# A quarter of the last stage's expert sums moved from TensorE to VectorE

## What was changed

One number in SHARES: the share of slots that DVE folds in the stage "last", up to the last 28 slots.

```
-SHARES = {..., "pscore": 1.0, "last": 0.0, "last_end": 0.5}
+SHARES = {..., "pscore": 1.0, "last": 0.25, "last_end": 0.5}
```

More of the change, by code:

```diff
@@ L2871 @@
              {"ssd": 16, "ssmout": 6, "ssmst": 4, "qkv": 8, "attn0": 30, "attn1": 34, "mix": 40, "norm2": 6, "pscore": 45, "route": 37})
-SHARES = {"tokproj": 1.0, "ssd": 0.3, "attn0": 0.35, "attn1": 0.35, "mix": 0.8, "norm2": 0.5, "pscore": 1.0, "last": 0.0, "last_end": 0.5}
+SHARES = {"tokproj": 1.0, "ssd": 0.3, "attn0": 0.35, "attn1": 0.35, "mix": 0.8, "norm2": 0.5, "pscore": 1.0, "last": 0.25, "last_end": 0.5}
 def spans(E, order, dots, sums):
```

## The program it belongs to

```
def one(xb):                                     # a block of 128 tokens
    ...                                          # choose eidx (token, head, k) and the gates g
    act = gelu(einsum('thkd,td->thk', u[eidx], xb))
    return einsum('thk,thkd->td', g * act, v[eidx])
x = x + peer_ffn(rms_norm(x, norm2_g), ...)
```

## The kernel as it stood

| | us |
|---|---|
| median of three runs | 5837.87 |
| lowest, highest | 5829.23, 5845.77 |
| the profiled execution's own time | 5845.77 |
| its span, first to last instruction | 5844.0 |

### Its profile

One profiled execution on the slowest core, in us unless ns is written; L12 is line 12 of the kernel. 1 busy time (PEld: TensorE's weight loads), 2 busy tenths in 40 slices (PEclk: granted clock), 3 DMA queues, 4 the chain that ended last, 5 costly groups with the idle time before them and its releaser, 6 DMA issues. The chain is left out here.

```text
span 5844.0 us, 49577 instructions
## 1 busy us (share of the span) xinstructions
PE 4216.6 (72%) x15792; PEld 2571.0 (44%) x15792; DVE 3574.1 (61%) x7745; ACT 1179.5 (20%) x2949; POOL 2505.9 (43%) x2215
## 2 busy tenths in 40 slices
PE   6955982468667897369777777586677798637777
PEld 5334872453333675153334666273343386312222
DVE  4055537766668546675677767785667754854443
ACT  2042320111322211020332212111142201101111
POOL 0000010246545444345555434236655543377776
PEclk9965995789788998689888989788888899879999
DMA  4311740469777889489888976468877798599999
GB/s 133 115 58 45 249 141 1 160 217 330 253 258 255 296 300 311 159 275 361 311 294 312 371 268 236 157 210 290 289 261 261 252 351 282 180 355 407 406 381 373
DMA packets 579370, 1484.63 MB, mean 254 GB/s; under 512 B 60088, under 2 KB 251160, under 8 KB 572600
## 3 DMA queue, kind: packets, MB, share of 16 engines
q0 software_dynamic: 307200, 1115.82, 52.9%
q1 hardware_dynamic: 258952, 331.39, 16.9%
q10 hardware_dynamic: 12960, 34.26, 1.5%
HBM read 1435.37 MB, written 45.93 MB: 253 GB/s over the span
## 5 line engine op out<-in xcount | busy, mean ns | idle before, releaser
L2640 PE MATMUL duo<-vring,diag 128*128 128x512 f32 x2772 | 1427.8, 653 | 519.7 <-ACT diag L2621 200.3
L2526 POOL DMA_INDIRECT uring<-in_peer_u,eidx x1024 | 1206.9, 1179 | 1196.5 <-DVE uring L2558 724.0
L2593 POOL DMA_INDIRECT vring<-in_peer_v,eidx x1024 | 1120.3, 1094 | 1141.2 <-PE duo L2640 558.9
L2558 DVE SCALAR_TENSOR_TENSOR uring<-uring,xr 128x1024 f32<-128x1024 f32 x1040 | 1259.1, 1222 | 484.0 <-DMA uring<-in_peer_u,eidx 441.9
L2640 PEld LDWEIGHTS duo<-vring,diag 128*128 128x128 f32 x2772 | 524.0, 204 | 1280.0 <-issue 873.5
L637 PE MATMUL duo<-wt,xT 128*128 128x512 f32 (+3 forms) x1440 | 610.9, 584 | 89.7 <-DMA wt<-in_w_in 88.8
L2673 DVE SCALAR_TENSOR_TENSOR x_tok<-vring,wt,x_tok 128x1024 f32<-128x1024 f32 x347 | 448.5, 1293 | 157.7 <-DMA vring<-in_peer_v,eidx 138.7
L2621 ACT ACTIVATE diag<-ident,wt 128x128 f32<-128x128 f32 x677 | 258.7, 397 | 989.2 <-PE duo L2640 861.1
L637 PEld LDWEIGHTS duo<-wt,xT 128*128 128x128 f32 (+1 forms) x1440 | 243.6, 180 | 446.7 <-issue 353.2
L492 PE MATMUL duo<-xT,wx 128*128 128x264 f32 (+1 forms) x1536 | 376.7, 409 | 38.3 <-DMA wx<-in_w_in 38.1
L492 PEld LDWEIGHTS duo<-xT,wx 128*128 128x128 f32 x1536 | 311.2, 205 | 93.4 <-DMA wx<-in_w_in 38.5
(11 more groups left out here) (462 smaller groups left out, 5077.8 us busy)
## 6 DMA issues: line engine op xcount, KB each, us to landing
wt<-in_w_in SPq DMA_DIRECT2D x32, 2048.0 KB, 14.1
wx<-in_w_in SPq DMA_DIRECT2D x48, 1024.0 KB, 7.5
wm<-in_w_in SPq DMA_DIRECT2D x32, 1024.0 KB, 14.1
wm<-in_w_branch_a SPq DMA_DIRECT2D x32, 1024.0 KB, 10.6
wq<-in_peer_wq SPq DMA_DIRECT2D x32, 1024.0 KB, 9.0
tokm<-tout ACTq DMA_DIRECT2D x64, 256.0 KB, 5.3
eb<-decays SPq DMA_DIRECT2D x32, 512.0 KB, 6.0
s_h<-in_state_ssm SPq DMA_DIRECT2D x16, 1024.0 KB, 9.0
```

Of the source, the lines that this page charges most:

```text
L2526: pool.indirect_dma_start(out=E.rings.urows[K % E.ur], out_offset=None, in_=table, in_offset=bass.IndirectOffsetOnAxis(ap=E.tiles[q][3][:, ...
L2558: dve.scalar_tensor_tensor(row, row, 1.0, G.xr[:, q % 2, :], ALU.mult, ALU.mult, accum_out=G.pre[:, q % 2, j:j + 1]).then_inc(G.dotted, 1)
L2593: pool.indirect_dma_start(out=E.rings.vrows[K % E.vr], out_offset=None, in_=table, in_offset=bass.IndirectOffsetOnAxis(ap=E.tiles[q][3][:, ...
L2640: mm = pe.matmul(G.bank[6 + c][0:m, :], G.diag[:, R % DR, 0:m], E.rings.vrows[K % E.vr][:, c * BANK:(c + 1) * BANK], start=first, stop=las ...
```

## On the chip

Run time went up by 1.5%.

| | before | after |
|---|---|---|
| median of four runs, us | 5839.93 | 5930.25 |
| lowest, highest | 5829.23, 5845.77 | 5915.26, 5935.11 |
| profiled execution's own time | 5845.77 | 5921.76 |
| its span | 5844.0 | 5920.0 |

The ratio is 1.0152, with a 95% interval of 1.0129 to 1.0176, so +75 to +103 us. By the medians the change costs 90 us, by the two profiled executions 76 us. The forecast was +64.

The account below looks back on a forecast made before the run. POOL's gathers, nearly tied with DMA and lengthened by two-input DVE instructions, were taken to set the pace. The middle's 517 + 74 + 31 = 622 us against 557 gave +65, the tail -1: 5838 + 64 = 5902 us, range 5862 to 5958.

Parts of the forecast that it names:

- POOL's step is the pace, and two-input instructions lengthen it: Last half: POOL needs 1.24 us per unhindered gather, DMA 1.28; DVE instructions with two SBUF inputs hold gathers up.
- The fold's wait makes a run of a fold and two dots: On DVE, each fold waits for its v row, then fold, dot and dot run back to back, about 3.6 us.
- Where fold and v gather stand: The fold's v gather lies about 1.4 u gathers behind that of the dot ahead, so DVE idles about one pair longer.
- Price of a run, 1.46 us: POOL's loss per fold with two dots behind it, the middle of 1.16 and 1.76 us; 51 folds cost 74 us.
- The middle's sum: From 5205 to 5762 us: 517 + 74 + 31 = 622 us for 417 gathers, against 557, so +65.
- The price of a run of two, 0.6 us on average: POOL's loss when only one dot follows a fold; the low end used it: 592 us, +35.
- The signs that it named: From 5205 us: mean gather 1.19 us, DMA share about 0.9, issue to landing near 6 us, PE waiting mostly for v.
- The tail, -1 us: After the last u gather: six more folds cost POOL +2 us, six shorter holdups by PE save 3 us.
- Worth nothing: PE's work taken away: Taking 57 slots, 98 us of matmuls, from PE and their diagonals from ACT gains nothing in the middle.
- The DMA cover rival: DMA still paces and the folds fit into DVE's idle time: 0 to +15 us, chance 0.10.
- the faster one: PE delays the rings, so relieving it shortens middle and tail: -30 us, 5808 us, chance 0.05.
- The much slower one: POOL misses gaps more often or PE's granted clock falls: +106 to +165 us, 5944 to 6003, chance 0.15.

Follow-up runs that it names:

- the late folds: The changed kernel with each fold of the last half placed three v slots later on DVE: 5837.31 us, ratio 1.0012.

## Review

### Why the prediction came out as it did

It had the sign, and the time lies in the range. The size was low: +64 for +90 by the medians and +76 by the profiled pair. By its steps:

- **POOL's step is the pace, and two-input instructions lengthen it.** Held. The excess of the gathers grew by 72 us, and with PSUM operands it is nil.
- **The fold's wait makes a run of a fold and two dots.** The wait held, and it turned out to be needed: without it the same instructions cost nothing. The two dots held for 29 of 52 folds only. Behind 16 there were four, which the prediction had named as a sign that its sum is wrong.
- **Where fold and v gather stand.** Near: DVE waits 223.9 us ahead of 52 folds, 4.3 each. A pair more than a dot's wait before (1.25 us) would be 3.8. The longer wait fits the runs with more than two dots.
- **Price of a run, 1.46 us.** Held for the run that it meant. With each gather's excess over 0.94 us counted to the run beside which it asked, 28 runs of a fold and two dots cost 1.51 us each, and 81 at the share 0.5 cost 1.46. The 16 with four dots cost 2.25. 70 lone dots cost 0.27 each, for the 0.26 of the sum.
- **The middle's sum.** 622 us for 417 gathers is 1.492 each; measured 635 for 419, 1.515. The 0.023 us are 10 us. The terms are further off than their sum: the runs cost some 90 us for the 74, because a third had four dots, and only 70 dots were left alone instead of 119, 19 us for the 31. The two misses stem from the same long runs and cancel in part. POOL's idle time is the third: 133.3 us for 419, 0.318 and not 0.30, 8 us, 5.9 of them in the one wait.
- **The price of a run of two, 0.6 us on average, failed.** This is the step behind the low end, +35. It assumed that a gather asks anywhere in an instruction. Behind a wait it was less: 0.25 us for a fold and one dot (six cases at both shares), 0.35 for two dots behind a PSUM fold (28 cases). Without a wait it was next to nothing: a dot and a late fold cost 0.15 us where a lone dot beside them cost 0.11, as POOL asks at an instruction's end. Had the folds stood elsewhere, this term alone would have given +35 for nothing measurable. The low end of the range, not the forecast, rested on it.
- **The signs that it named.** The mean gather came to 1.20 us for the 1.19 forecast. The DMA share fell to 0.95 and not to about 0.9, though the bytes fell further, from 394 to 346 GB/s over the middle. PE waited mostly for v rows, 233.6 of its 244.1 idle us. The time from issue to landing can't be read in the changed kernel's profile.
- **The tail, -1 us.** Near: 82 us before and after, so 0. 46 v gathers took 47.5 us, and 48.3 before.
- **Worth nothing: PE's work taken away.** Held, by the run with PE kept busy and by the late folds. The rival's granted clock did fall, to 0.81, but it set no pace. What it would have done in the tail didn't come: 0.96 there.
- **The end of the shortfall.** The profiled execution was the second fastest of five of the changed kernel, and that of before the slowest of its four. 14 us of the 26 lie there, the spread between executions, and have no cause in the profile.

The DMA cover rival is refuted by the share (0.95) and the time, the faster one by the sign. The much slower one did not come: +90 lies below its +106. Its longer runs did, in a third of the cases, at 2.25 us each.

The Trainium skill (SBUF — State Buffer, Who interferes with whom) says that a VectorE instruction with at most one SBUF input, outside the 2-port modes, does not contend with GpSimd. By that rule, the trace agrees: 432 gathers of 937 ns beside 270 such instructions, 216 dots and 54 folds. That the held moment is the reading of the gather's index column, as the prediction takes it to be, was not tested by any run.

### What to carry to other kernels

When an engine takes over work whose input lands late, the wait is paid by what is queued behind it, and here by a third engine: place such work a few steps later, where its row has landed. When GpSimd issues gathers at nearly the rate of the DMA engines, look at the length of each gather beside VectorE's instructions, and put one operand of the hot ones into PSUM. An engine's idle share (DVE's half) tells nothing of such a cost; the mean length of the other engine's instruction does.

### What the runs showed of the hardware that I had not expected

A gather on POOL was held at one moment only, about 0.14 us after its start, and was then 0.80 us from its end; DVE was not held by it (dots of 1.22 us in all kernels). So whether 57 more DVE instructions cost 0 or 90 us depended on what stood behind them. Ends of dots in a row are 1.15 us apart, and POOL, asking 1.24 us after it was let through, comes too late and is held for the whole next dot. A late fold's end is 1.20 us behind its dot's, POOL asks 0.05 us after it, and the next dot starts only 0.12 us after it. A second operand from PSUM left the dots as long as they were (1217 ns for 1222) and the folds too (1289 for 1287).
